# First block and unit loaded as f32 and rounded on the engines, the last stage's mean on ScalarE, and the samples' keys behind the outputs

### What does this kernel compute?

```python
h = einsum('btd,de->bte', x, w_in)          # GLA q,k,v,r,ga; HGRN q,f,i,r; merge gates
log_alpha = log_sigmoid(ga @ w_gate_lr + b_gate_lr) / 16
o_a, s_gla_new = chunked_recurrence(q, k, v, log_alpha, s_gla)
p_a = (head_rmsnorm(o_a, gla_norm_g) * silu(gr)) @ w_br_gla
f = lb + (1 - lb) * sigmoid(hf);  kh = (1 - lb) * sigmoid(-hf)
o_b, s_hgrn_new = chunked_recurrence(silu(hq), kh, hi, log(f), s_hgrn)
p_b = (head_rmsnorm(o_b, hgrn_norm_g) * silu(hr)) @ w_br_hgrn
y = (sigmoid(mg_a) * p_a + sigmoid(mg_b) * p_b) @ w_out
z = ALPHA * x + y
out = (z - mean(z)) * rsqrt(var(z) + EPS) * ln_g + ln_b
```

### What does the change do?

The first block of x and the first unit's weights are loaded by SyncE as f32 into space that `onT` fills later, and rounded to bf16 by DVE, ScalarE and GpSimd. Block 1 is loaded in quarters, and its `ga`, q and k products take each quarter in turn. The first gates, the first two `ga` products and the first values use banks of `O` and `X` instead of the ring. The bounds of the HGRN gates are computed later. In the last stage ScalarE computes the mean, DVE's bias of the tile before goes ahead of the scaled row, and the last tile's bias is wholly on DVE. In HGRN steps the samples' late part follows the outputs.

```diff
+    sb.cur = (nc.sbuf_base + 63) // 64 * 64 + 8 * TT * 2
+    xf = sb.alloc("xf", [128, 4096], F32)
+    wf = sb.alloc("wf", [128, 6144], F32)
...
     def sp_program(e):
         e.dma_start(out=fin[:, 128:256], in_=wga_d).then_inc(ld_wga.s, ld_wga.up(by=16))
+        for j in range(4):
+            e.dma_start(out=xf[:, j * 1024:(j + 1) * 1024], in_=xb_d[0, :, j * 1024:(j + 1) * 1024]).then_inc(
+                ld_xp[0][j].s, ld_xp[0][j].up(by=16))
...
+        for j in (1, 0, 2):
+            e.dma_start(out=wf[:, j * 2048:(j + 1) * 2048], in_=wg_d[0, :, j * 2048:(j + 1) * 2048]).then_inc(
+                ld_w0[j].s, ld_w0[j].up(by=16))
...
     def pool_program(e):
-        for j in range(4):
-            e.dma_start(out=xT[:, 2 * j:2 * j + 2, 0:BLK],
-                        in_=xb_d[0, :, j * 1024:(j + 1) * 1024].rearrange("p (c t) -> p c t", c=2)).then_inc(
-                ld_x0[j].s, ld_x0[j].up(by=16))
-        for j in (1, 0, 2):
-            pool_weights(e, 0, j)
...
-        for b in range(1, 4):
+        e.wait_ge(ld_w0[1].s, ld_w0[1].at())
+        e.tensor_copy(wu[0][:, 3072:4096], wf[:, 3072:4096]).then_inc(w0_pool.s, w0_pool.up("k"))
+        e.wait_ge(ld_w0[0].s, ld_w0[0].at())
+        e.tensor_copy(wu[0][:, 1024:2048], wf[:, 1024:2048]).then_inc(w0_pool.s, w0_pool.up("r"))
+        for j in range(4):
+            e.dma_start(out=xT[:, 2 * j:2 * j + 2, BLK:2 * BLK],
+                        in_=xb_d[1, :, j * 1024:(j + 1) * 1024].rearrange("p (c t) -> p c t", c=2)).then_inc(
+                ld_xp[1][j].s, ld_xp[1][j].up(by=16))
+        for b in range(2, 4):
...
     def pe_program(e):
-        bank = pe_bank(e, ("ga", 0), ga_act, 0)
+        bank_of["ga", 0] = O[:, 0:512]
...
             if c % 2 == 0:
-                e.wait_ge(ld_x0[c // 2].s, ld_x0[c // 2].at())
+                e.wait_ge(w0_dve.s, w0_dve.at("x", c // 2))
...
             if c % 2 == 1 and c < 7:
-                pe_zeros(e, 8)
+                pe_zeros(e, 4)
         mm.then_inc(fill_done.s, fill_done.up("ga", 0))
+        pe_zeros(e, 5)
...
+    def pe_first(e, st):
+        s = st.s
+        bank_of["ga", 1] = O[:, 0:512]
+        pe_bank(e, ("q", s, 0), qe_dve, s, 0)
+        pe_bank(e, ("k", s, 0), ke_dve, s, 0)
+        for c in range(8):
+            if c % 2 == 0:
+                e.wait_ge(ld_xp[1][c // 2].s, ld_xp[1][c // 2].at())
+            x = xT[:, c, BLK:2 * BLK]
+            mg = e.matmul(O[0:16, 0:512], lhsT=wga[:, c, :], rhs=x, start=(c == 0), stop=(c == 7))
+            if c == 7:
+                mg.then_inc(fill_done.s, fill_done.up("ga", 1))
+            for name, base in (("q", st.wq), ("k", st.wk)):
+                mm = e.matmul(bank_of[name, s, 0], lhsT=wu[0][:, base + c * 128:base + (c + 1) * 128], rhs=x,
+                              start=(c == 0), stop=(c == 7))
...
     def pe_gla(e, st, p):
         if s == 1:
             pe_mm1(e, p, 0)
-            pe_update(e, p, 0)
-            e.wait_ge(ld_x[1].s, ld_x[1].at())
-            pe_ga(e, 1)
...
+            pe_first(e, st)
             pe_a(e, st)
...
     def pe_hgrn(e, st, p):
         pe_mid(e, s)
-        pe_late(e, s)
         for h in range(p.nh):
             pe_output(e, p, h)
+        pe_late(e, s)
...
     def dve_program(e):
+        for j in range(4):
+            e.wait_ge(ld_xp[0][j].s, ld_xp[0][j].at())
+            e.tensor_copy(xT[:, 2 * j:2 * j + 2, 0:BLK],
+                          xf[:, j * 1024:(j + 1) * 1024].rearrange("p (c t) -> p c t", c=2)).then_inc(
+                w0_dve.s, w0_dve.up("x", j))
...
+        e.wait_ge(ld_w0[1].s, ld_w0[1].at())
+        e.tensor_copy(wu[0][:, 2048:3072], wf[:, 2048:3072]).then_inc(w0_dve.s, w0_dve.up("q"))
...
+        dve_scan(e, steps[0], 0)
+        e.wait_ge(ld_w0[0].s, ld_w0[0].at())
+        e.tensor_copy(wu[0][:, 0:1024], wf[:, 0:1024]).then_inc(w0_dve.s, w0_dve.up("r"))
...
     def act_program(e):
         for ti in range(ntile):
-            e.wait_ge(ln_dve.s, ln_dve.at(ti, "mean"))
+            e.wait_ge(z_dve.s, z_dve.at(ti))
...
+            e.activation(out=nm[ti % 4][0:m, :], in_=zs[ti % 4][0:m, :], func=AF.Copy, scale=-1.0 / D).then_inc(
+                norm_act.s, norm_act.up(ti, "mean"))
...
+            if ti == ntile - 1:
+                continue
...
     def dve_final(e):
             e.scalar_tensor_tensor(x[0:m, :], (O, X)[ti % 2][0:m, :], 0.5 / ALPHA, x[0:m, :], op0=ALU.mult,
                                    op1=ALU.add, accum_out=zs[q][0:m, :]).then_inc(z_dve.s, z_dve.up(ti))
-            e.wait_ge(z_dve.s, z_dve.at(ti))
...
-            e.tensor_scalar(nm[q][0:m, :], zs[q][0:m, :], -1.0 / D, None, op0=ALU.mult).then_inc(
-                ln_dve.s, ln_dve.up(ti, "mean"))
-            e.wait_ge(ln_dve.s, ln_dve.at(ti, "mean"))
+            if ti > 0:
+                dve_bias(e, ti - 1)
+            e.wait_ge(norm_act.s, norm_act.at(ti, "mean"))
...
             e.scalar_tensor_tensor(y[0:m, :], x[0:m, :], nm[q][0:m, :], lng[0:m, :], op0=ALU.add,
                                    op1=ALU.mult).then_inc(ln_dve.s, ln_dve.up(ti, "g"))
-            if ti > 0:
-                dve_bias(e, ti - 1)
```

More of the change, by code:

```diff
@@ L228, in build_program @@
     ld_x = [sig(f"ld_x{b}") for b in range(5)]
-    ld_x0 = [sig(f"ld_x0_{j}") for j in range(4)]
+    ld_xp = [[sig(f"ld_x{b}_{j}") for j in range(4)] for b in range(2)]
+    ld_w0 = [sig(f"ld_w0f_{j}") for j in range(3)]
     ld_w = [[sig(f"ld_w{i}_{j}") for j in range(4)] for i in range(2)]
@@ L255, in build_program @@
     mrg_dve, z_dve, ln_dve, y_dve = sig("mrg_dve"), sig("z_dve"), sig("ln_dve"), sig("y_dve")
+    w0_dve, w0_act, w0_pool = sig("w0_dve"), sig("w0_act"), sig("w0_pool")
     ebl_pool, qe_pool, conv_pool = sig("ebl_pool"), sig("qe_pool"), sig("conv_pool")
@@ L336, in sp_program @@
             e.wait_ge(y_dve.s, y_dve.at(ti))
-            e.wait_ge(y_pool.s, y_pool.at(ti))
+            if ti < ntile - 1:
+                e.wait_ge(y_pool.s, y_pool.at(ti))
             e.dma_start(out=y_d[r0:r0 + m, :], in_=yt[ti % 6][0:m, :]).then_inc(
@@ L470, in pool_program @@
         e.wait_ge(ld_lnb.s, ld_lnb.at())
-        for ti in range(ntile):
+        for ti in range(ntile - 1):
             m = min(128, TT - ti * 128)
@@ L542, in pe_program @@
             if c % 2 == 0:
-                e.wait_ge(ld_x0[c // 2].s, ld_x0[c // 2].at())
-            mm = e.matmul(bank[0:16, :], lhsT=wga[:, c, :], rhs=xT[:, c, 0:BLK], start=(c == 0), stop=(c == 7))
+                e.wait_ge(w0_dve.s, w0_dve.at("x", c // 2))
+            mm = e.matmul(O[0:16, 0:512], lhsT=wga[:, c, :], rhs=xT[:, c, 0:BLK], start=(c == 0), stop=(c == 7))
             if c % 2 == 1 and c < 7:
-                pe_zeros(e, 8)
+                pe_zeros(e, 4)
         mm.then_inc(fill_done.s, fill_done.up("ga", 0))
+        pe_zeros(e, 5)
         e.wait_ge(const_dve.s, const_dve.at("wlr"))
@@ L566, in pe_zeros @@
                      stop=True)
+    def pe_first(e, st):
[13 more added lines that the diff above has]
+                              start=(c == 0), stop=(c == 7))
+                if c == 7:
+                    mm.then_inc(fill_done.s, fill_done.up(name, s, 0))
     def pe_gla(e, st, p):
@@ L572, in pe_gla @@
             pe_mm1(e, p, 0)
-            pe_update(e, p, 0)
-            e.wait_ge(ld_x[1].s, ld_x[1].at())
-            pe_ga(e, 1)
-        pe_fm(e, st, "q", 0)
-        if s == 1:
-            pe_a(e, st)
[L579 to L586, removed]
+            pe_first(e, st)
+            pe_a(e, st)
+        else:
+            pe_fm(e, st, "q", 0)
+            if p is not None:
+                pe_mm1(e, p, 0)
+            pe_fm(e, st, "k", 0)
+            pe_early(e, s)
+        if s == 2:
+            e.wait_ge(ld_x[3].s, ld_x[3].at())
+            pe_ga(e, 3)
+        if p is not None:
             pe_update(e, p, 0)
         pe_fm(e, st, "r", 0)
+        pe_fm(e, st, "r", 1)
         if s == 0:
@@ L591, in pe_gla @@
             pe_ga(e, 4)
-        pe_fm(e, st, "r", 1)
-        if 0 < s and s + 1 < 16:
+        if 1 < s and s + 1 < 16:
             pe_a(e, steps[s + 1])
@@ L596, in pe_gla @@
         pe_v(e, st, 0)
+        if s == 1:
+            e.wait_ge(ld_x[2].s, ld_x[2].at())
+            pe_ga(e, 2)
         if p is not None:
             pe_output(e, p, 0)
+        if s == 1:
+            pe_a(e, steps[2])
         pe_v(e, st, 1)
@@ L637, in pe_a @@
     def pe_a(e, st):
-        bank = pe_bank(e, ("a", st.s), gate_act, st.s, 0, "x")
+        if st.s < 2:
+            bank = bank_of["a", st.s] = O[:, 512:1024]
+        else:
+            bank = pe_bank(e, ("a", st.s), gate_act, st.s, 0, "x")
         e.wait_ge(ga_act.s, ga_act.at(st.b))
@@ L644, in pe_wait_weights @@
     def pe_wait_weights(e, st, base):
-        if st.b == 0:
+        if st.s == 0:
+            if base == st.wq:
+                e.wait_ge(w0_dve.s, w0_dve.at("q"))
+            elif base == st.wk:
+                e.wait_ge(w0_pool.s, w0_pool.at("k"))
```

(87 more changed lines are left out.)

### What did one profiled run look like?

One profiled execution on the slowest core, in us unless ns is written; L12 is line 12 of the kernel. 1 busy time (PEld: TensorE's weight loads), 2 busy tenths in 40 slices (PEclk: granted clock), 3 DMA queues, 4 the chain that ended last, 5 costly groups with the idle time before them and its releaser, 6 DMA issues.

```text
span 858.2 us, 18019 instructions; the slowest of 8 cores (853.4 to 858.2 us)
## 1 busy us (share of the span) xinstructions
PE 818.9 (95%) x5762; PEld 474.1 (55%) x5762; DVE 484.1 (56%) x958; ACT 456.6 (53%) x752; POOL 330.7 (39%) x365
## 2 busy tenths in 40 slices
PE   7999999999999999999999999899999999999993
PEld 2446565656566565556655656455555555555441
DVE  1346667666666678767767866833212122214997
ACT  2367476666566687668668677714111111113664
POOL 4033444444444456454445554623212221111333
PEclk9999999999999999999999999999999999999997
DMA  8972633625544525452732653251518220113633
GB/s 123 159 138 81 142 106 101 147 87 137 116 126 94 115 83 100 105 100 87 159 96 62 122 126 85 83 105 55 116 28 147 50 47 12 42 50 105 273 142 126
DMA packets 52330, 89.66 MB, mean 104 GB/s; under 512 B 29344, under 2 KB 34912, under 8 KB 51088
## 3 DMA queue, kind: packets, MB, share of 16 engines
q1 hardware_dynamic: 42704, 59.16, 22.6%
q0 software_dynamic: 9536, 29.36, 21.5%
HBM read 85.18 MB, written 26.28 MB: 130 GB/s over the span
## 4 chain that ended last, share of the span: by engine, by line
PE 80%; DVE 8%; issue 5%; DMA 3%; ACT 2%; DVEq 0%; POOLq 0%; SPq 0%; POOL 0%; ACTq 0%
PE R L666 28%; PE R L884 25%; PE R L678 13%; DVE xt L1435 2%; PE X L708 2%; PE O L723 2%; PE O L728 1%; DVE P L1285 1%; DMA kd<-keT 1%; PE O L900 1%; DVE S L1366 1%; DVE yt L1461 1%; PE R L692 1%; DMA xT<-xb 1%; DVE keT L1236 1%
## 5 line engine op out<-in xcount | busy, mean ns | idle before, releaser
L666 PE MATMUL R<-xT,wu 128*128 128x512 bf16 x1280 | 295.1, 382 | 1.3 <-DVE QI L1248 1.3
L666 PEld LDWEIGHTS R<-xT,wu 128*128 128x128 bf16 x1280 | 122.6, 98 | 137.9 <-issue 7.0
L678 PE MATMUL R<-wu,xT 128*128 128x256 bf16 x1024 | 121.9, 272 | 2.0 <-DVE S L1366 0.7
L480 POOL TENSOR_TENSOR G<-G,rst 128x512 f32<-128x512 f32 x64 | 87.2, 1380 | 94.5 <-ACT rst L1075 94.5
L884 PE MATMUL R<-xT,wu 128*128 128x413 bf16 (+1 forms) x640 | 120.8, 341 | 1.8 <-DVE S L1366 1.4
L884 PE MATMUL R<-onT,wu 128*128 128x413 bf16 (+1 forms) x640 | 118.7, 338 | 0.0
L457 POOL TENSOR_TENSOR mT<-m,thb 128x413 bf16<-128x413 f32 (+1 forms) x40 | 42.2, 1055 | 172.4 <-DVE thb L1424 172.4
L678 PEld LDWEIGHTS R<-wu,xT 128*128 128x128 bf16 x1024 | 97.3, 98 | 20.3 <-issue 7.3
L1420 DVE SCALAR_TENSOR_TENSOR m<-tha,R 128x413 f32<-128x413 bf16 (+1 forms) x40 | 23.4, 586 | 143.2 <-PE R L884 143.2
L1148 ACT ACTIVATE tha<-R 128x413 bf16<-128x413 f32 (+1 forms) x40 | 20.7, 518 | 145.7 <-PE R L884 145.7
L503 POOL TENSOR_TENSOR Sbf<-P,EbL 128x512 bf16<-128x512 f32 x64 | 65.8, 1036 | 68.5 <-DVE P L1285 65.1
(11 more groups left out here) (150 smaller groups left out, 1111.6 us busy)
## 6 DMA issues: line engine op xcount, KB each, us to landing
S<-s SPq DMA_DIRECT2D x32, 512.0 KB, 3.6
s<-S SPq DMA_DIRECT2D x32, 512.0 KB, 3.2
wu<-wh POOLq DMA_DIRECT2D x16, 512.0 KB, 7.4
wu<-fw POOLq DMA_DIRECT2D x8, 1024.0 KB, 9.8
xt<-xtok SPq DMA_DIRECT2D x16, 512.0 KB, 7.3
y<-yt SPq DMA_DIRECT2D x16, 512.0 KB, 2.6
wu<-wg POOLq DMA_DIRECT2D x12, 512.0 KB, 11.0
xT<-xb POOLq DMA_DIRECT2D x3, 1024.0 KB, 28.9
```

Source lines behind the costliest of these rows:

```text
L480: e.tensor_tensor(G[p.w2][:, j, :], G[p.w2][:, j, :], rst[:, 0 if p.gla else j, :], op=ALU.mult).then_inc(t1_pool.s, t1_pool.up(p.s, j))
L666: mm = e.matmul(bank, lhsT=wu[st.slot][:, col:col + 128], rhs=xT[:, c, st.t0:st.t0 + BLK], start=(c == 0), stop=(c == 7))
L678: mm = e.matmul(bank[:, j * 256:(j + 1) * 256], lhsT=xT[:, c, t0:t0 + 128], rhs=wu[st.slot][:, st.wv + c * 256:st.wv + (c + 1) * 256], sta ...
```

### How long did it take before?

| | |
|---|---|
| time, median of 3 | 858.96 us (857.31 to 860.2) |
| profiled execution: its own time | 860.1 us |
| profiled execution: span of the slowest core | 858.2 us |
| spans of the 8 cores | 853.4 to 858.2 us |
| busy: PE, DVE, ACT, POOL | 95%, 56%, 53%, 39% |

### Faster or slower?

New time over old: 1.0111, so slower.

The changed kernel takes 868.83 us (median of 7) against 858.96 us: 9.9 us slower. Two of the seven runs of each kernel were in a slower state, with a lower granted clock on some cores; by the means of the other five, 868.18 and 858.66 us, it is 9.5 us slower, a ratio of 1.0111 (95% interval 1.0091 to 1.0131). The profiled execution spans 867.9 us on its slowest core (core 0); the eight cores average 864.5 us, and 855.2 us before.

A forecast was written before the change was run, and what follows sets the result against it. The prediction took cast loads to bound the start and DVE the last stage, with PE over 90% busy between. From 858.96 us it subtracted 7 (start), 5.0 (end) and 0.3 (samples' keys), giving 846.7 us, range 841 to 852.

The forecast's parts named there:

- the move that was priced least: HGRN steps: the samples' keys placed behind the outputs, forecast to save 0.3 us at most.
- 5.0 us of gain: Last stage: 4.2 us from 12 tiles at 0.35 each, plus 0.8 us at the end.
- That DVE is the limit: Last stage: bound by DVE, not PE; its chain takes 3.82 us a tile where PE gave one in 3.47.
- the mean can hide on ScalarE: Last stage: ScalarE's mean is hidden behind the bias, part of the 4.2 us saved over 12 tiles.
- DVE falls level with PE: Last stage: without the mean and its waits, DVE matches PE's pace, saving 0.35 us in each of 12 tiles, 4.2 us.
- The end of the last tile: End: ScalarE's 0.73 us half-row copy goes, GpSimd's add becomes one full-width DVE pass; 0.8 us saved.
- 7 us of gain: Start: 6.5 us from an earlier first projection, plus 0.5 us from PE no longer standing behind the transposed keys.
- their 390 GB/s: Start: full load rate, from the last stage's 220 GB/s at share 0.56; x takes 5.4 us, weights 7.7.
- The forecast's 13.5 us: Start: the first projection can start near 13.5 instead of 20.12, saving 6.5 us.
- the right sign and 0.5 us: Start: PE no longer stands behind the transposed keys, a gain of 0.5 us.
- The way to slower that was named: Start: block 1 lands 10 us after step 0's work; with no last-stage gain about 862 us; chance of slower 0.03.
- near 25: Start: block 1, 6.4 us at 165 GB/s, lands near 25 us, about when step 0's products end.

### Why was the prediction wrong?

846.7 us was forecast and 868.83 measured, 22 us more. About 9 of these come from the samples' keys, 7 from the start and 5 from the last stage.

**The main cause of the 9.9 us is the move that was priced least.** In the HGRN steps the samples' keys were put behind the outputs, and the prediction gave that 0.3 us of gain at most. Done alone in the kernel before, it took that from 859.42 to 868.10 us; undone in the changed kernel, it left 860.27 us. The step that failed: only PE's own order was weighed, not what the outputs release. They release a product on GpSimd, 1.27 us for each head, which then runs at the same time as three small DVE passes over SBUF. Those took 2.7 us instead of 0.6, PE stood 2.79 us instead of 1.60 in each of three units, and after each stand its granted clock fell to the lower level, so that 16 products took 5.20 us instead of 3.62. Both shares are of like size: PE stood 5.0 us more, and spent 8.1 us more at half clock, which cost some 4. With the order kept and GpSimd merely made to wait for the keys, the passes were back at 0.17 and 0.28 us, and the kernel took 860.77 us.

The Trainium skill, page "SBUF — State Buffer", section "SBUF: two separate sides", states that DVE and GpSimd share one pair of SBUF ports, held exclusively for a whole instruction, and that DVE needs it in a 2-port performance mode, or for passes with two SBUF inputs when the GpSimd instruction reads SBUF too. The traces agree: `S<-S,s_e,R` (128x128), a DVE pass with one operand from PSUM, takes 0.34 us in the mean whether it begins inside a GpSimd product with 0.3 us or more of that left (252 times in the kernel before) or with none beside it (630 times), and only passes that read SBUF alone were slow.

**The last stage: 5.0 us of gain was forecast, 0.3 us of loss was measured** (from the first sum pass to the end 71.2 us before and 71.5 after, in means over the cores: 2.5 us more in the tiles, 2.2 us less behind the last sum pass). That DVE is the limit and that the mean can hide on ScalarE was right: without GpSimd's additions a tile took PE's own 3.45 us and the kernel 860.31 us. The step that failed is "DVE falls level with PE": it kept the old durations of passes that were moved. The bias, now right behind the sum pass, met GpSimd's addition in 15 of 16 full tiles and took 1.71 us instead of 0.74. Against this loss of 0.97 us a tile stand 0.50 us saved with the mean and its waits, and 0.25 us because the scaled row, 1.52 us in the mean, met the addition no more and took 1.27. It did not drift out of that: the scaled row waits behind the bias, ScalarE's copy behind the scaled row, and GpSimd's addition behind the copy, so that the two meet again one tile later. The end of the last tile was mis-sized the other way: 2.2 us, not 0.8.

**The start: 7 us of gain was forecast, and ScalarE's first gate pass (a SiLU) of step 2 came at 62.8 us instead of 62.9.** Three things are seen in the trace; for the last there is a run too.
- The loads were the failed term, with their 390 GB/s: a rate divided by a share in the last stage, taken as the ceiling of the start. The f32 loads moved 301 GB/s at a share of 0.95, about 317 if full. The last quarter of x landed at 11.9 to 13.1 us, where 2 us and 2 MB at 390 GB/s make 7.4, and the weights of q and k, the first of three pieces, at 16.4 to 18.0 us; the other two pieces landed about 3 and 6 us behind. The rate alone does not explain this: at 317 GB/s from 2 us on, x and the first piece land at 12 us. In the first 10 us core 0 moved only 206 GB/s, and when the first piece landed there, 4.4 MB had moved, about 1 MB of it for pieces that were not needed yet. The first projection began 0.6 us sooner, not 6.5. The forecast's 13.5 us for it does not follow from its own terms either: 2, 5.4, 7.7 and 1 us make 16.1, a gain of 4.0, and with the first piece of weights alone they make 11.
- The rounding of a weight piece on GpSimd ran beside DVE's copy of the identity, which took 1.07 us instead of 0.22, and PE waited for that copy.
- Step 1 gave back the rest: the gate's low-rank product was spread over the q and k products, and its chain began only behind them. With it made whole first, and the keys put back, step 2's first gate pass came 3.4 us sooner than with the keys put back alone. What it gave back was those 0.6 us and the wait for the transposed keys, which fell from 2.0 us in the mean to nothing; for this the forecast had the right sign and 0.5 us. That the loads themselves set the first projection was read, not tried.

The way to slower that was named (block 1 landing 10 us after step 0's work) did not happen. Block 1's last quarter landed at 33 to 36 us and not near 25, but PE did not wait for it on any core.

### What carries over to other kernels?

Before an instruction is moved, list what its end releases on the other engines and what runs there at that moment: in this kernel a DVE pass that read SBUF alone and started beside a GpSimd product was mostly slowed by about what was left of that. A duration read from a profile belongs to a pass in its place, so a pass that is moved needs its price looked up anew, at its new neighbours. A wait of PE that grows by a microsecond can cost nearly as much again in the granted clock (here 5.0 and 4 us); read that column for the stretch behind the wait.

### What did the runs show of the hardware?

- Small DVE passes suffer most, for their size, from a GpSimd neighbour: a cast of 128x32 took 0.17 us alone and 1.24 us beside a GpSimd product of 1.27 us. A one-column `nm<-zs` pass took 0.15 us either way, so not every pass over SBUF is slowed.
- After a stand of PE of 2.79 us the granted clock fell in 24 of 24 cases in the changed kernel (three units, eight cores), in 22 of 24 in the kernel before with the keys moved alone, and in 18 of 24 in the changed kernel without GpSimd's additions; after the stands of 1.60 us of the kernel before it fell in 8 of 24. What else decides that was not tried.
- Products of unlike shape among one another cost PE time: 24 products spread over three accumulators, 8 of them with weights of 16 columns, took 6.8 us. Three came in 0.85 us, where a row of like ones takes 0.65: 0.2 us for each narrow product, half of it ahead of it and half behind. Whether the narrow weights or the change of accumulator costs this was not tried.
